# Sixteen DRAM-to-DRAM cache copies are issued in the feed-forward stage instead of the state space stage

## What was changed

The 16 copies are taken out of the `ssd` stage. ScalarE issues all of them one after the other in `ffn_up`, before its first `hold`; each still adds to the semaphore that the last wait of the kernel looks at.

```diff
-def ffn_up(nc, ins, outs, u_T, g_T, ident):
+def ffn_up(nc, ins, outs, u_T, g_T, ident, late, moved):
...
                 act.wait_ge(ready, 3)
+                for out, src in late:
+                    act.dma_start(out, src).then_inc(moved, 16)
                 hold(0, 0)
...
-            ssd(nc, ins, outs, proj, y_b, ident, [(dense.lane(36), 0, 1), (copies_lane(kept[17:], moved), 0.12, 0.68)])
+            ssd(nc, ins, outs, proj, y_b, ident, [(dense.lane(36), 0, 1)])
...
-            ffn_up(nc, ins, outs, u_T, g_T, ident)
+            ffn_up(nc, ins, outs, u_T, g_T, ident, kept[17:], moved)
```

## The computation

```python
def dilated_sample(qkv, old_bufs, slopes):
    for gi, (w, d) in enumerate(DIL_PAIRS):          # (128, 1), (512, 4), (2048, 16)
        kv = jnp.concatenate([old_bufs[gi], qkv[:, :, 1:, sl]], axis=1)
        wb = old_bufs[gi].shape[1]
        ...
        bufs.append(kv[:, kv.shape[1] - wb:])

def conv_ffn(u, conv0, lp):
    h = u @ lp['ffn_w_up']                           # 1024 -> 2 * 2816
    hp = jnp.concatenate([conv0, h], axis=1)
    c = lp['ffn_conv_b'] + sum(hp[:, k:k + T] * cw[k] for k in range(FFN_CONV))
    y = (jax.nn.silu(c[..., :D_FF]) * c[..., D_FF:]) @ lp['ffn_w_down']
```

## Baseline

| what | value |
|---|---|
| time, median of 3 runs | 3552.44 us (3538.53 to 3556.58) |
| span of the profiled execution (no time of its own is on record) | 3549.8 us |
| TensorE busy, share of the span | 3140.3 us, 88% |
| queue q1 (SyncE's loads and stores) | 303226 packets, 266.17 MB |
| queue q10 (ScalarE's: the cache copies among others) | 38934 packets, 76.94 MB |
| copies of the 2048 window, 8 of | 4088.0 KB each |
| copies of the 512 window, 8 of | 1016.0 KB each |
| granted TensorE clock, 1280 to 1400 us (`ssd`) | 1.00, 0.96, 0.96 per 40 us |
| granted TensorE clock, 1400 to 1520 us (`ssd`) | 0.83, 0.76, 0.68 per 40 us |
| TensorE busy, 2690 to 2740 us (`ffn_up`) | 50.00 of 50 us, clock 1.00 |
| DMA to landing of one 512 KB half of a block's weights (`ffn_up`) | 3.8 / 4.5 / 5.3 us (least, median, most) |

### Profiler output for the unedited kernel

One profiled execution on the slowest core, in us unless ns is written; L12 is line 12 of the kernel. 1 busy time (PEld: TensorE's weight loads), 2 busy tenths in 40 slices (PEclk: granted clock), 3 DMA queues, 4 the chain that ended last, 5 costly groups with the idle time before them and its releaser, 6 DMA issues. The chain is left out here.

```text
span 3549.8 us, 43728 instructions
## 1 busy us (share of the span) xinstructions
PE 3140.3 (88%) x15292; PEld 2087.9 (59%) x15292; DVE 1312.9 (37%) x3270; ACT 659.8 (19%) x1569; POOL 491.8 (14%) x364
## 2 busy tenths in 40 slices
PE   5899998789999878488989968989969999998998
PEld 4677766555566555354554545535548888884443
DVE  2111122224543247434555534313345556561000
ACT  1111000002212124223333322114421111110000
POOL 0001000003320023310000001001113232320000
PEclk8999999899989889799999988989979999999999
DMA  7544252426753167942111134330011111114000
GB/s 141 121 94 94 89 148 85 124 80 209 246 151 92 54 203 264 320 133 48 34 31 35 43 99 134 121 124 20 30 43 43 41 43 41 44 28 154 32 31 24
DMA packets 342341, 345.45 MB, mean 97 GB/s; under 512 B 56545, under 2 KB 313153, under 8 KB 340950
## 3 DMA queue, kind: packets, MB, share of 16 engines
q1 hardware_dynamic: 303226, 266.17, 26.0%
q10 hardware_dynamic: 38934, 76.94, 6.9%
HBM read 289.70 MB, written 110.01 MB: 113 GB/s over the span
## 5 line engine op out<-in xcount | busy, mean ns | idle before, releaser
L283 PE MATMUL d_ps<-d_w,mixer_u_T 128*128 128x288 f32 (+2 forms) x2048 | 646.7, 450 | 16.9 <-PEq L144 13.9
L287 PE MATMUL d_ps<-mixer_u_T,d_w 128*128 128x352 f32 x1152 | 428.9, 498 | 64.9 <-ACT d_ob L307 25.2
L283 PEld LDWEIGHTS d_ps<-d_w,mixer_u_T 128*128 128x128 f32 x2048 | 378.6, 200 | 145.6 <-issue 59.2
L2831 PE MATMUL down_ps<-down_w,feed_g_T 128*128 128x512 f32 x704 | 304.6, 595 | 9.9 <-DMA down_w<-ffn_w_down 9.9
L287 PEld LDWEIGHTS d_ps<-mixer_u_T,d_w 128*128 128x128 f32 x1152 | 206.2, 199 | 173.3 <-issue 89.0
L2831 PEld LDWEIGHTS down_ps<-down_w,feed_g_T 128*128 128x128 f32 x704 | 134.2, 191 | 178.7 <-issue 168.0
L3040 PE MATMUL ffn_ps<-up_u_T,ffn_w 128*128 128x264 f32 x704 | 165.1, 394 | 0.7 <-DVE ffn_taps L3182 0.7
L3040 PE MATMUL ffn_ps<-ffn_T,ffn_w 128*128 128x264 f32 x704 | 163.8, 386 | 0.0
L3040 PE MATMUL ffn_ps<-up_u_T,ffn_S 128*128 128x264 f32 x704 | 163.8, 386 | 0.0
L307 DVE COPY d_ob<-d_ps 128x288 f32<-128x288 f32 (+3 forms) x144 | 66.4, 462 | 236.8 <-PE d_ps L283 148.5
L3397 PE MATMUL tail_ps_a<-feed_g_T 128*128 128x512 f32 (+1 forms) x288 | 138.0, 630 | 11.8 <-DMA feed_g_T<-w_out 7.6
(11 more groups left out here) (463 smaller groups left out, 4093.3 us busy)
## 6 DMA issues: line engine op xcount, KB each, us to landing
out_dil_sample<-cache_dil_w ACTq DMA_DIRECT2D x8, 4088.0 KB
ffn_w<-ffn_w_up SPq DMA_DIRECT2D x44, 512.0 KB, 4.5
cmp_rows<-cache_nsa_kv SPq DMA_DIRECT2D x128, 128.0 KB
graw<-d_ob SPq DMA_DIRECT2D x72, 176.0 KB
mix_gate<-graw SPq DMA_DIRECT2D x24, 528.0 KB, 5.8
dils_qb<-proj SPq DMA_DIRECT2D x24, 512.0 KB, 6.9
d_w<-w_in SPq DMA_DIRECT2D x24, 512.0 KB, 5.5
ssd_x<-proj SPq DMA_DIRECT2D x29, 384.0 KB, 5.1
```

Source lines behind the costliest of these rows:

```text
L283: mm = pe.matmul(self.ps[u % 2][0:rows, 0:cols], self.u_T[:, k, r0:r0 + rows], self.view(i)[:, k, :], start=(k == 0), stop=(k == DK - 1))
L287: mm = pe.matmul(self.ps[u % 2][:, 0:cols], self.view(i)[:, k, x, :], self.u_T[:, k, c * third:(c + 1) * third], start=(k == 0), stop=(k = ...
L2831: mm = pe.matmul(ps[i % ring][:, 512 * h:512 * (h + 1)], lhs_T[:, k, r0:r0 + m], w[:, k, 512 * h:512 * (h + 1)], start=(k == 0), stop=(k = ...
```

## Forecast, written ahead of the run

The prediction took TensorE to bound both stages, the up projection without a gap. It summed +90 us in the up projection and -64 us in the state space stage to +26 us: 3578 us, range 3552 to 3610.

## Timing with the edit

The kernel now needs 1.4% more time.

The changed kernel takes 3608.94 us, the median of four runs (3582.24 to 3629.71), beside 3550.21 us for the kernel before (3538.53 to 3556.58). (The first three runs of the kernel before are those of the table further up; a fourth was added.) The ratio is 1.0145, with a 95% interval of 1.0096 to 1.0194: slower by about 1.5%, a small change that is still clear of the spread of the runs. The profiled execution has a time of its own of 3629.71 us and a span of 3627.9 us; it is the slowest of the four.

A forecast was written before the change was run, and what follows sets the result against it.

The forecast's parts named there:

- the mechanism in the up projection: Up projection: 41.8 MB of copies saturate the DMA engines for about 130 us; block 2's weights land after them.
- The stall in the up projection: Before block 2: its load lands at about 2778 us, block 1 ends at about 2693; TensorE stalls 85 us.
- issuing the copies on ScalarE's queue would cost nothing: Up projection start: 16 issues of 0.52 us end near 2652 us; half a block's slack hides the delayed first copy.
- this queue might block: Up projection: were ScalarE's queue to block, the stall would start earlier and cost up to 40 us more.
- The clock after the stall: Up projection, after the stall: some 5 us lost to a lower TensorE clock.
- the size of the gain in the state space stage: State space stage: moving the copies out gains 60 to 65 us, entered in the sum as 64 us.
- The waits of the projection's matmuls: State space stage: TensorE stands for 25.2, 3.9 and 19.6 us, 49 us together, which the change would remove.
- The 15 us on top, for the clock: State space stage: clock falls 0.83 to 0.68, matmuls of 459 ns take 670 and 770; some 15 us.
- waits for starved projection weights: State space stage: queues alternate packet for packet with the large copies, so projection weights starve and TensorE stands 49 us.
- strongest case for a faster kernel: Weights get more than one small packet per large one: 40 us stall, 65 us gain, about 3527 us; faster 0.1.

## Review

### Why the prediction came out as it did

The main cause: issued all at once, the 16 copies (41.8 MB) hold the DMA engines for some 125 to 130 us, the weights of the third block of the up projection come through one 512-byte piece for each large packet of the copies and land only when these have ended, and TensorE stands still for 83.1 us (79.6 us in a second profile). With the copies left out the up projection takes 584 us instead of 664 to 668 us. Leaving the state space stage gives back 41 to 42 us. The sum is +43 us in the first pair of profiles and +38 us with the second profile of the changed kernel; two sets of runs measured +59 us (3608.9 against 3550.2 us) and +46 us (3599.6 against 3554.0 us). What is over the sum fits the spread of the granted clock over executions (in the first profile 29 us in the dilated attention's stage, which runs ahead of everything that was changed).

- The direction and the mechanism in the up projection were right. The forecast was 3578 us, slower, as the sum of +90 us in the up projection and -64 us in the state space stage: +26 us. The measured change is +59 us, and +46 us in the second set. That 3608.9 us still lie inside the range of 3552 to 3610 us is in part luck: they do so by 1 us, one of the four runs (3629.7 us) lies outside, and part of the 59 us is the clock of these executions, of which the forecast says nothing.
- The stall in the up projection was forecast at 85 us from three things in the profile of the kernel before: the copies' rate, the time of the load, and one packet of the weights for one of the copies. It was 83.1 us. In the stall the queues took 201 packets each, 0.10 MB against 10.20 MB. That the size of the piece decides was shown by reading as many weight bytes in 8 KB pieces: the stall fell to 27.9 us. The Trainium skill has the rule on its page "DMA: Bandwidth & Descriptors", section "Queues, rings and completion order": a DMA engine round-robins between the queues that have work, a packet at a time. This trace agrees in the turns, 201 to 201. The same passage of the Trainium skill gives about 9 to 17 descriptors as typical for a packet; here the trace differs, since 0.10 MB in 201 turns is one 512-byte piece per turn.
- That issuing the copies on ScalarE's queue would cost nothing was right: the 16 issues took 10.2 us, and TensorE did not wait for ScalarE's copy out of PSUM. That this queue might block, at up to 40 us more, did not come. It was SyncE's queue that stood, 101.6 us in the issue of one small load, behind two starved loads; that cost nothing more, as the same loads were awaited anyway.
- The clock after the stall was put at 5 us. In the first 50 us after it TensorE ran 213 matmuls where the kernel before ran 227, at a granted clock of 0.95 against 1.00: 14 at 0.22 us, 3 us. The up projection as a whole grew by 84.2 us, 1.1 us beyond the stall.
- The step that failed is the size of the gain in the state space stage: 60 to 65 us forecast, 41 us measured (347.7 to 306.8 us; 307.4 us without any copies). The term that was mis-sized is the one for the clock. The waits of the projection's matmuls did go, 50.1 us down to 6.5 us, where 49 us were forecast; 3.9 us of those 49 stand in both kernels. The 15 us on top, for the clock, came to 4: they were taken from granted clocks of 0.83 to 0.68 over the stretch and from two groups of slow matmuls, but those averages count the time in which TensorE stands (0.57 and 0.56 in the two long waits, near the lower of its two levels), and the slow groups are the first few matmuls after a wait. For the same 286 to 289 matmuls TensorE's busy time fell from 69.5 to 65.6 us, 4 us. A few microseconds came back as other waits: those of the state space mixer's transposes for VectorE rose from 9.9 to 15.5 us; VectorE is busy for 61.3 us of the 77 us in which TensorE is busy for 65.6.
- The forecast also read those waits as waits for starved projection weights, and there the path was another. The copies did starve the loads of that stage, but the two long waits ended with copies out of PSUM on ScalarE and VectorE. In program order these stand behind steps of the mixer, and VectorE stood 21.1 and 18.8 us for the mixer's own inputs. Weights alone would have held TensorE for 17 of the 25.2 us in the first wait; in the second they had landed before it ended. With the large copies gone the same steps of the mixer start without a wait for a DMA. The size came out right all the same, since the forecast took the length of the waits from the profile and not from the loads.
- The forecast's strongest case for a faster kernel, more than one small packet per large one and a stall of 40 us, is excluded by the equal counts of packets and by the stall of 83.1 us.

That the copies' bytes as such are harmless in the up projection is shown by the kernel with one large and one small copy per pair of blocks: 3516.4 us, with TensorE busy 50.00 of 50 us and weights landing in 5.2 us at most. The time is lost by issuing all at once, not by the stage. That kernel's bursts of about 16 us each ended before the next load of weights went out; how long a burst such a load can meet without loss was not tried.

### What to carry to other kernels

A stage with idle DMA engines can take background copies for nothing when each burst ends before the next needed load goes out, as here with 16 us bursts between loads 25 us apart; one burst of 125 to 130 us cost 83.1 us. Compare the length of the whole queued burst (here 125 to 130 us) with the time that the loaded buffers cover (two blocks, 50 us), and count the pieces of the load that comes behind it: at one turn per large packet, 128 pieces of 512 bytes per engine are 128 large packets. When counting what a stall costs in clock, take busy time of the same instructions with and without it, not the mean clock of a stretch that contains the stall. When a wait ends with another engine's copy, ask what that engine stood for before it: here it was a late load of its own.

### What the runs showed of the hardware

- With two queues full, their packet counts were equal or nearly so, whatever the size of a packet: 201 to 201 and 185 to 185 with 512-byte pieces beside 51 to 54 KB packets, 233 to 220 with 8 KB pieces, and 180 to 179 in the kernel before. The text reads this as one packet of each in turn on every engine. A turn then took about 2.4 to 2.7 us (30 us x 16 / 201, and / 180).
- With 8 KB pieces a block has 13 packets per engine where the data are 10; the three tiny ones are by their number the completion writes of its three loads. They seem to take turns like data: the counts of 233 to 220 come out near each other only with the tiny packets among the 220.
- A queue can hold its own sequencer: with two loads of 1024 pieces waiting, the issue of a third small load took 101.6 us. In the kernel before, the issue of a weight load in the state space stage took 37.9 us beside the large copies, 1.3 us at most in the changed one. ScalarE's queue took 16 copies, 41.8 MB in 896 packets, in 10.2 us.
- The same instructions, those of the dilated attention's stage, took 413 to 443 us over six profiles; from 816 to 1200 us the granted clock was 0.89 in the kernel before and 0.89, 0.89, 0.85, 0.84 and 0.82 in the others, with no order by the change. Over the runs of one kernel the time followed the mean clock: the kernel before took 3540 us at 0.929 and 3582 us at 0.919. What sets the clock of an execution stays open.
